# Moving the convolution of v, a SiLU and a weight cast within the heads of a gated-delta stage

**Trace summary.** One profiled execution on the slowest core, in us unless ns is written; L12 is line 12 of the kernel. 1 busy time (PEld: TensorE's weight loads), 2 busy tenths in 40 slices (PEclk: granted clock), 3 DMA queues, 4 the chain that ended last, 5 costly groups with the idle time before them and its releaser, 6 DMA issues. The chain is left out here.

```text
span 3549.7 us, 65011 instructions
## 1 busy us (share of the span) xinstructions
PE 3439.4 (97%) x25088; PEld 3274.4 (92%) x25088; DVE 2011.8 (57%) x3415; ACT 1491.8 (42%) x3083; POOL 763.5 (22%) x621
## 2 busy tenths in 40 slices
PE   7999999999999999999999999998999999999998
PEld 7999999988998898777999999998999899999998
DVE  6655556745555555543666655667342665556555
ACT  5222235545445455432444444444322732223444
POOL 3332311102112112000333223334001232231000
PEclk9999999999999999999999999999999999999999
DMA  4232246722121123596011111012432332233654
GB/s 160 77 86 73 79 155 211 232 81 67 61 67 61 62 67 111 189 372 224 21 44 37 43 43 32 29 32 81 134 97 77 105 91 73 76 88 121 209 191 140
DMA packets 343927, 372.72 MB, mean 105 GB/s; under 512 B 20981, under 2 KB 252223, under 8 KB 343503
## 3 DMA queue, kind: packets, MB, share of 16 engines
q1 hardware_dynamic: 334694, 339.49, 30.4%
q0 software_dynamic: 8880, 29.21, 2.3%
q10 hardware_dynamic: 84, 0.35, 0.0%
HBM read 297.42 MB, written 71.55 MB: 104 GB/s over the span
## 5 line engine op out<-in xcount | busy, mean ns | idle before, releaser
L657 PE MATMUL ps<-p_hi,w_hi 128*128 128x352 f32 x912 | 305.2, 335 | 3.0 <-PEq L120 1.5
L657 PE MATMUL ps<-p_hi,w_lo 128*128 128x352 f32 x912 | 294.2, 323 | 0.0
L657 PE MATMUL ps<-p_lo,w_hi 128*128 128x352 f32 x912 | 293.8, 322 | 0.0
L1936 PE MATMUL ps<-p_hi,w_hi 128*128 128x352 f32 x768 | 259.4, 338 | 0.0
L1936 PE MATMUL ps<-p_hi,w_lo 128*128 128x352 f32 x768 | 255.4, 333 | 0.0
L1936 PE MATMUL ps<-p_lo,w_hi 128*128 128x352 f32 x768 | 255.0, 332 | 0.0
L657 PEld LDWEIGHTS ps<-p_hi,w_hi 128*128 128x128 f32 x912 | 172.8, 189 | 5.1 <-issue 1.9
L2782 PE MATMUL ps<-op_hid_hi,w_hi 128*128 128x384 f32 (+1 forms) x528 | 171.7, 325 | 4.2 <-DVE w_lo L2457 2.5
L2782 PE MATMUL ps<-f_hid_hi,w_hi 128*128 128x352 f32 x528 | 171.5, 325 | 1.7 <-DVE w_lo L2457 1.5
L657 PEld LDWEIGHTS ps<-p_lo,w_hi 128*128 128x128 f32 x912 | 172.9, 190 | 0.0
L657 PEld LDWEIGHTS ps<-p_hi,w_lo 128*128 128x128 f32 x912 | 172.1, 189 | 0.0
(11 more groups left out here) (675 smaller groups left out, 10939.4 us busy)
## 6 DMA issues: line engine op xcount, KB each, us to landing
w_raw<-in_ffn_w_out_dram SPq DMA_DIRECT2D x136, 256.0 KB, 3.2
w_raw<-in_w_in_dram SPq DMA_DIRECT2D x67, 512.0 KB, 3.9
sa_v<-in_cache_v_dram SPq DMA_DIRECT2D x120, 256.0 KB, 6.9
w_raw<-in_ffn_w_in_dram SPq DMA_DIRECT2D x48, 512.0 KB, 5.2
sa_k<-in_cache_k_dram SPq DMA_DIRECT2D x72, 256.0 KB, 5.8
f_s<-in_ffn_w_out_dram SPq DMA_DIRECT2D x64, 256.0 KB, 3.3
pair_s<-in_ffn_w_out_dram SPq DMA_DIRECT2D x64, 256.0 KB, 3.3
d_hid<-f_gb SPq DMA_DIRECT2D x44, 264.0 KB, 2.2
```

The source lines that it names most:

```text
L657: mm = nc.tensor.matmul(m.ps[:, bank, 0:CH], a[:, k, w], b[:, f, cols(c)], start=(f == 0 and i == 0), stop=(f == KT - 1 and i == 2))
L1936: mm = nc.tensor.matmul(m.ps[:, (k + c) % 2, 0:CH], a[:, k, f * P:(f + 1) * P], x[:, f, cols(c)], start=(j == 0), stop=(j == len(terms) - 1))
```

**Old kernel.**

| what | value |
|---|---|
| time, median of 3 runs (lowest to highest) | 3552.63 us (3551.73 to 3557.09) |
| profiled execution: its time, its span | 3551.73 us, 3549.7 us |
| TensorE matmul busy | 3439.4 us (97%) |
| VectorE, ScalarE, GpSimd busy | 2011.8 us (57%), 1491.8 us (42%), 763.5 us (22%) |
| granted TensorE clock, mean | 0.985 |
| TensorE's waits in 1695 to 2500 us (about the stage), sum of the list | 18.1 us |
| largest of them: next head's token transposes for ScalarE's copies | 4.2 us in 9 times |
| Gram products for VectorE's products, in the first head | 3.5 us, once |

**Reference program.**

```python
def gated_deltanet(qkv, z, a, b, conv_state, S0, conv_w, a_log, dt_bias, norm_w):
    xp = jnp.concatenate([conv_state, qkv], axis=1)
    c = xp[:, 0:L] * conv_w[0]
    for i in range(1, CONV_W):                 # CONV_W = 4
        c = c + xp[:, i:i + L] * conv_w[i]
    q, k, v = jnp.split(jax.nn.silu(c), ...)   # 8 heads of 128
    ...
    o, S = gated_delta_chunked(q, k, v, g, beta, S0)
    return rmsnorm(o, norm_w) * jax.nn.silu(z), new_conv, S

# in gated_delta_chunked: a triangular solve for each chunk, then a scan over the chunks
    sol = lax.linalg.triangular_solve(eye + lower, rhs, left_side=True, lower=True)
    S, o = lax.scan(step, S0, xs)
```

**Change tried.** Four pieces of work change places. On VectorE the `gather` and the first `product` of v go from between the clamps to behind the two `base` calls ahead of the solve, the second product to the end of level 2 and the third to the end of level 4. On ScalarE the cast of the weights of v goes from the end of level 1 to ahead of level 1, right behind the last SiLU of z, and the SiLU of the next head's k goes from within the last state update to behind it.

```diff
@@ scalar, head
                 for c in range(3):
-                    take(h, "z", c, weights=False)
+                    take(h, "z", c)
@@
                 for lev in range(1, LEVELS):
                     for x in range(2):
                         moves(2 * (lev - 1) + x, x, P if lev < LAST else P // 2)
-                    if lev == 1:
-                        n, k = unit(h, "z")
-                        if exists(n + 2):
-                            high(n + 2, k)
                     if lev == 2:
@@
                     nc.scalar.copy(vn[:, t % 2, :], m.ps[:, 2, 0:P]).then_inc(v_moved, 1)
                     if more and t in ends:
                         take(h, *ends[t])
-                    if more and t == TT - 1:
-                        silus(h + 1, 1)
                     act.wait_ge(o_mm, TT * h + t + 1)
@@
                     if not more and t == 5:
                         other(7)
+                if more:
+                    silus(h + 1, 1)
@@ vector, head
                 for x in range(3):
                     clamps(x)
-                    if x == 1:
-                        gather(h, 2)
-                        product(h, 2, 1)
                 for t in range(NT):
                     products(t)
-                    if t == 3:
-                        product(h, 2, 2)
@@
                 base(0)
                 turned(1, 1)
                 base(1)
-                product(h, 2, 3)
+                gather(h, 2)
+                product(h, 2, 1)
                 for lev in range(1, LEVELS):
                     for x in range(2):
                         update(lev, x)
@@
+                    if lev in (2, 4):
+                        product(h, 2, lev // 2 + 1)
                     if lev == 3:
```

**Effect.** Slower: a run takes 0.68% more time than it did.

The changed kernel takes 3572.72 us (median of 8 runs, 3564.53 to 3585.63) against 3552.18 us before (8 runs, 3545.46 to 3557.09): a ratio of 1.0068, 95% interval 1.005 to 1.0086. The ratios in this document are estimated from the runs themselves and are not the quotient of two medians, which is 1.0058 here. Slower was right; the 3560.8 us and the range up to 3568 us were too low.

The account below looks back on a forecast made before the run. TensorE was taken to set the pace in the gated-delta stage, so only its waits count. SiLU 2.1, cast 2.1 and convolution 6 less a 2 us credit gave 8.2 us slower, 3560.8 us; range 3553 to 3568 us.

Parts of the forecast that it names:

- The step that failed first: Convolution of v: only the two steps moved into the solve were priced; gather and first product ahead of level 1 got nothing.
- The second step: Updates behind the two convolution steps moved into the solve: TensorE loses 0.25 plus 0.5 us, eight times: 6 us.
- the working: Updates behind the two moved steps come 0.45 and 0.7 us late, against an estimated slack of 0.2 us each.
- The third step: Stretch before the products, freed of the convolution: TensorE's one 3.5 us wait in the first head shrinks, credited 2 us.
- as the forecast had it for the other heads: Stretch before the products: in most heads VectorE waits there for other engines, so moving the convolution away wins nothing.
- The ScalarE terms: SiLU of k behind the last state update and weight cast ahead of level 1: about 0.3 us each, seven times, 2.1 us each.
- this exchange: Next head's first transposes: of about 0.8 us SiLU work ahead, 0.53 us falls into TensorE's existing wait; about 0.3 us remains.

**Why the direction was right and the size wrong.**

**The main cause.** The moved convolution steps of v make VectorE late for the subtraction that each level of the triangular solve needs, and TensorE, which waited 1.0 us for it before, waits 18.2 us, in a kernel that became 0.68% slower (0.5% to 0.86%, which is 18 to 31 us). With the convolution alone moved the kernel lost 0.5% (0.33% to 0.66%) and TensorE waited 21.0 us for the subtraction; with only ScalarE's cast and SiLU moved the ratio was 0.9995 (0.9982 to 1.0007). From VectorE's copy of one head's first state to that of the next, heads without a stretch of low clock took 100.8 us before, 102.5 us with the whole change and 102.4 us with the convolution alone.

**The step that failed first: the start of the convolution had no term.** The forecast of 8.2 us priced the second and the third product of the convolution, at the ends of levels 2 and 4, and left out the gather and the first product ahead of level 1. In the example head of the trace before VectorE had there a product of 1.84 us and then 2.22 us of idle time. In their place the moved steps took 5.6 us from the start of the gather to the end of the product, because of GpSimd's work beside them: the plain multiply took 2.45 us beside GpSimd's product of k and its decay, and the first product took 2.12 us beside the masks that follow on GpSimd. With GpSimd's product moved ahead of the solve they took 0.78 and 1.34 us, the wait of 0.89 us behind level 1 went, and all waits for the subtraction fell from 18.2 to 11.4 us. With the gather and first product back in their old place they fell to 11.1 us, at a ratio of 1.0035 (1.0022 to 1.0048). In both of these runs a head without a stretch of low clock took 101.5 us instead of 102.5 us. So this missing term is 1 us a head and about 7 us of waits in all, the largest part of what the sum missed. The 0.78 us multiply and its neighbour could have been read beforehand: the trace before has GpSimd's product at 1937.46 us for 3.15 us, right beside the place that the steps moved to, and a clamp of 0.43 us that took 1.62 us beside another GpSimd product.

The Trainium skill's page "SBUF — State Buffer", section "Who interferes with whom", says that VectorE and GpSimd share a port pair as an exclusive lock, which a `tensor_scalar` in a two-port mode holds, and for reads also an instruction with two SBUF inputs, and that the later one waits for the other's whole instruction. The traces agree: the multiply that started 0.2 us after GpSimd's product ended 0.6 us after it and took 2.45 us, and 0.78 us without that neighbour.

**The second step: eight heads alike.** The forecast took 0.25 us for the update behind level 3 and 0.5 us for the one behind level 5, times eight. The trace after shows 0.25 and 0.54 us in a usual head. Behind level 3 the working holds: counted from the start of TensorE's product ahead of it, the update starts 1.66 us later instead of 1.19 us, so 0.47 us late, and about half of that was slack. Behind level 5 the match is luck: the update is 0.48 us late and not 0.7 us, but there was no slack where 0.2 us was assumed. In the last head VectorE also splits the attention output behind each level and had no idle time ahead of the updates of levels 2 to 5 even before. TensorE waited 6.5 us there for the subtraction (1.25, 2.49 and 2.76 us behind levels 1, 3 and 5), against 1.7 us in each other head, and the granted clock fell to 0.59 from 2473.5 to 2476.6 us and to 0.54 from 2487.4 to 2491.0 us, behind the two longest of these waits. From the first Gram product of the last head to its first state copy the change cost 7.0 us (56.2 against 49.3 us); with the last head's convolution put back 3.8 us of that went.

**The third step: a credit that was none.** The forecast credited 2 us for TensorE's wait of 3.5 us for VectorE's products ahead of the solve, which it took to be in the first head; the table of the profile before says so too. The wait lies in the last head, where it ends at 2433.65 us, and it stayed at 3.4 us after the change. With the convolution gone from there VectorE waits 3.08 us for GpSimd instead, as the forecast had it for the other heads.

**The ScalarE terms.** 2.1 us each for the SiLU and the cast were too much. The moved SiLU makes TensorE wait 4.4 us, but takes away all but 0.4 us of the 4.2 us for the token copies: almost nothing is lost, since the first wait only replaces the second. The forecast saw this exchange and still kept 0.3 us a head. The cast makes 1.7 us of waits, close to the forecast, but in front of a wait for VectorE that absorbs it: with the cast in its old place that wait was 1.3 us instead of 0.89 us.

**The sum as it came out.** Forecast: 2.1 + 2.1 + 6 - 2 = 8.2 us. In the trace: 18.2 us less the 1.0 us before, for the subtraction, 1.7 us for the cast, 0.3 us for the SiLU, no credit, and 2.8 us less of other waits, 1.1 us of it behind the last head's solve. That is 16.4 us, by which the whole list of TensorE's waits in the stage rose, from 18.1 to 34.5 us. The lower clock behind the waits of the last head cost about 3 us more (an estimate: five groups of products there took 11.5 us, and 8.3 us at the full clock). Together about 19 us, inside the measured 18 to 31 us.

**What stays open.** The two profiles differ by 20.5 us in span, but not all of it where the waits are. From the first state copy of the first head to that of the last the changed kernel takes 726.2 us instead of 713.2 us, 13.0 us more, while the waits in that stretch grew by more. The clock makes up for most of it: the trace before has six short stretches in the heads in which a 352-column matmul takes 0.50 instead of 0.32 us, the changed one three. A head with one such stretch took 102.3 us before against 100.8 us without, and 104.0 us after against 102.5 us, so three stretches fewer are worth about 4.5 us (an estimate from these rows). Outside the heads it went the other way: from 2500 to 2600 us the granted clock is 0.98 before and 0.89 after, and the changed profile is 4.8 us behind by the third token transposes of the first head, all of it in code that the change leaves alone. Whether any of that belongs to the change was not settled; between runs of the same kernel the clock and the time vary too. Why the clock falls behind some waits of the last head and not behind others was not settled either.

**What to carry to other kernels.**

A gap on VectorE is worth only what the work takes beside its neighbour there: read from the trace which GpSimd instruction runs in the gap, and price a `tensor_scalar` or a two-input step by a row in which it ran beside GpSimd. Price every moved step, also the one that seems to fit, and look at the first and last passes of a loop by themselves: here the last had other work in the same gap. A wait that a move adds ahead of another wait of the same engine costs only what the second does not absorb; a long wait can cost more than its length, where the granted clock falls behind it.

**What the runs showed of the hardware that was not expected.**

Small VectorE instructions are held up as much as large ones. Beside GpSimd's product of 128x1152 elements the weight split of 128x1024 took 3.17 us instead of 1.21 us, and beside its next product, of 32x1024, a copy of three columns took 1.85 us instead of 0.16 us. It goes both ways: a pair of GpSimd's masks took 2.50 us, and 3.54 us with a convolution product beside it (spans on this engine are rough).

A late update can cost TensorE its clock as well. In the last head of the five kernels that have v's third product behind level 4 there, TensorE waited 2.6 to 2.8 us behind level 5, and in a stretch of 3.6 to 4.3 us soon behind that wait the granted clock was 0.50 to 0.54, which is the lower level. In the three kernels with the old places it waited 0.5 us, and the clock was 1.00. Behind the wait of 2.5 us at level 3 it was not always so: sixteen products took 2.64 to 3.65 us in three of the five kernels, and 2.05 us, the time at the full clock, in the other two.
